# RMS norms of a two-layer diffusion backbone applied to the product instead of the operand, and the latent norms moved into the projection blocks

**Profiler page.** One profiled execution on the slowest core, in us unless ns is written; L12 is line 12 of the kernel. 1 busy time (PEld: TensorE's weight loads), 2 busy tenths in 40 slices (PEclk: granted clock), 3 DMA queues, 4 the chain that ended last, 5 costly groups with the idle time before them and its releaser, 6 DMA issues.

```text
span 3125.3 us, 43418 instructions
## 1 busy us (share of the span) xinstructions
PE 2999.2 (96%) x17065; PEld 2877.9 (92%) x17065; DVE 1491.7 (48%) x1825; ACT 999.6 (32%) x1439; POOL 903.7 (29%) x573
## 2 busy tenths in 40 slices
PE   7999998999999999897999999999989999999999
PEld 7999998999999999796888888787979999999999
DVE  8445555555445554745566556667342222222222
ACT  3111213111111121222777777777131111111111
POOL 0212121222122121112655556667212211121111
PEclk7999998999999999896999999999989999999999
DMA  5222221222122211120000000000201111111112
GB/s 204 96 81 81 81 94 34 81 81 74 60 67 81 87 67 60 60 89 8 8 7 2 7 5 7 8 7 1 108 21 48 41 40 47 40 40 47 40 40 81
DMA packets 45538, 166.69 MB, mean 53 GB/s; under 512 B 5792, under 2 KB 7456, under 8 KB 45216
## 3 DMA queue, kind: packets, MB, share of 16 engines
q1 hardware_dynamic: 44912, 160.89, 15.2%
q10 hardware_dynamic: 560, 4.87, 0.4%
HBM read 156.15 MB, written 9.58 MB: 53 GB/s over the span
## 4 chain that ended last, share of the span: by engine, by line
PE 52%; issue 30%; POOL 14%; DVE 2%; ACT 1%; POOLq 0%; DVEq 0%; ACTq 0%
PE ps L907 52%; POOL p_lo L505 11%; POOL w_lo L489 2%; DVE x L1466 0%; POOL rot L516 0%; POOL q_tok L520 0%; DVE ps L1382 0%; POOL rot L514 0%; PE ps L1002 0%; ACT tmp L592 0%; PE ps L996 0%; DVE tmp L1406 0%; POOLq L504 0%; DVE h_lo L1447 0%; DVE mod_raw L1382 0%
## 5 line engine op out<-in xcount | busy, mean ns | idle before, releaser
L489 POOL TENSOR_TENSOR w_lo<-w_raw,w_hi 128x1024 fp32r<-128x1024 f32 (+2 forms) x190 | 465.4, 2450 | 1882.0 <-ACT w_hi L585 1882.0
L907 PE MATMUL ps<-h_hi,w_hi 128*128 128x384 f32 x2640 | 607.0, 337 | 37.1 <-DVE h_lo L1447 20.3
L907 PE MATMUL ps<-h_lo,w_hi 128*128 128x384 f32 x2640 | 604.1, 336 | 0.0
L907 PE MATMUL ps<-h_hi,w_lo 128*128 128x384 f32 x2640 | 603.2, 336 | 0.0
L907 PEld LDWEIGHTS ps<-h_hi,w_hi 128*128 128x128 f32 x2640 | 473.7, 190 | 42.1 <-issue 30.1
L585 ACT ACTIVATE w_hi<-w_raw 128x1024 fp32r<-128x1024 f32 (+2 forms) x190 | 194.7, 1025 | 956.3 <-PE ps L907 860.5
L907 PEld LDWEIGHTS ps<-h_lo,w_hi 128*128 128x128 f32 x2640 | 475.1, 189 | 0.0
L907 PEld LDWEIGHTS ps<-h_hi,w_lo 128*128 128x128 f32 x2640 | 474.1, 189 | 0.0
L1466 DVE SCALAR_TENSOR_TENSOR x<-ps,mod,x 128x256 f32<-128x256 f32 (+5 forms) x432 | 240.1, 612 | 457.4 <-PE ps L907 455.9
L505 POOL TENSOR_TENSOR p_lo<-p,p_hi 128x512 fp32r<-128x512 f32 (+1 forms) x304 | 389.9, 1297 | 232.6 <-ACT p_hi L830 228.5
L907 PE MATMUL ps<-hid_hi,w_hi 128*128 128x384 f32 x1536 | 348.7, 334 | 0.5 <-DVE x L1466 0.5
(11 more groups left out here) (142 smaller groups left out, 3530.4 us busy)
## 6 DMA issues: line engine op xcount, KB each, us to landing
w_raw<-in_wall_dram SPq DMA_DIRECT2D x174, 512.0 KB, 3.7
mod_raw<-in_mod_rows_dram SPq DMA_DIRECT2D x80, 512.0 KB, 3.5
x<-in_x_t_dram SPq DMA_DIRECT2D x8, 576.0 KB, 8.7
x_spill<-x ACTq DMA_DIRECT2D x1, 4608.0 KB, 13.9
x<-x_spill SPq DMA_DIRECT2D x1, 4608.0 KB, 13.6
out_dram<-x SPq DMA_DIRECT2D x8, 576.0 KB, 2.8
mod_shift<-in_mod_cols_dram SPq DMA_DIRECT2D x8, 512.0 KB, 14.6
mod_scale<-in_scale_rows_dram SPq DMA_DIRECT2D x8, 512.0 KB, 16.5
```

The lines of the kernel that those rows point to most:

```text
L489: pool.tensor_tensor(w_lo[s][:, 0:words], w_raw[s][:, 0:words], w_hi[s][:, 0:words].bitcast(F32), ALU.subtract).then_inc(w_lo_done, 1)
L907: ins = pe.matmul(out, lhs[a], rhs[b](cols), start=first and n == 0, stop=last and n == 2)
```

**Old kernel.**

| what | value |
|---|---|
| time, median of 3 runs | 3128.01 us |
| time of the profiled execution | 3127.27 us |
| its span | 3125.3 us |
| mean granted TensorE clock, share of full speed | 0.971 |
| PE busy (matmul) | 2999.2 us, 96% |
| DVE (VectorE) busy | 1491.7 us, 48% |
| ACT (ScalarE) busy | 999.6 us, 32% |
| POOL (GpSimd) busy | 903.7 us, 29% |
| mean DMA rate | 53 GB/s |

**Task.**

```python
def rmsnorm(x, g):
    return x * rsqrt(mean(x * x, axis=-1) + EPS) * g

# layer 0: mixer = short gated convolution; layer 1: mixer = multi-head latent attention
for i in range(2):
    sh1, sc1, g1, sh2, sc2, g2 = split(silu(cond) @ mod_w[i] + mod_b[i], 6)
    h = rmsnorm(x, norm1_g[i]) * (1 + sc1) + sh1
    x = x + g1 * mixer(h)
    h = rmsnorm(x, norm2_g[i]) * (1 + sc2) + sh2
    x = x + g2 * (square(relu(h @ mlp_w1[i])) @ mlp_w2[i])       # 1024 -> 4096 -> 1024

# inside the attention mixer
q   = rmsnorm(rmsnorm(h @ w_dq, q_norm_g) @ w_uq, qn_g)          # 1024 -> 384 -> 16 heads x 96
ckv, kpe = split(h @ w_dkv, [256]);  ckv = rmsnorm(ckv, kv_norm_g)
k, v = expand(ckv, kpe)                                          # 256 -> 16 heads x (64 + 64)
```

**Change tried.**

- The norms before MLP 0, the attention and MLP 1 no longer stand between the blocks. The high and low halves of x times gain (without the root and without the shift) are written while the block before still runs, tile by tile as that block lets go of h. Two more columns of the operand carry the shift vector, so that the block's product yields its contribution too (`wide`, 386 columns in the third group).
- The sums over the partitions and the spreading of the roots sit inside the first two, interleaved blocks of the next sub-layer. The eviction multiplies by the roots (VectorE), and the shift's product is added as a bias (ScalarE).
- In MLP 0 and 1 that holds for the first chunk; during that chunk's down blocks h is written over with its whole normed form, for the other seven chunks. In the first and the last chunk of MLP 0 the six modulation vectors are worked out in the four up blocks (`AHEAD_MODS`), two after each of the first two.
- The latents' norms are taken inside the projection blocks that follow them. The query units come straight behind the last projection block; the norm of the key/value latents, the turned rotary keys and their vector work lie between the query units.
- In the attention, the product of the probabilities waits for their high half, and only its last matmul waits for their low half.

```diff
...
+AHEAD_MODS = (0, 0, 1, 1, 2, 3)
+ROWS_AHEAD = 3
...
+            def high_tile(n, j):
+
+                for a, z, c in SEGS:
+                    ins = act.activation(h_hi[:, j, a:z], x[:, j, a:z], ACT.Identity, scale=gain[:, n, j, c:c + 1])
+                ins.then_inc(h_hi_done, 1)
+
+            def high_shifts(n):
+
+                shift = shift_of(n)
+                act.activation(h_hi[:, :, N:HN], mod[:, shift:shift + KT, :], ACT.Copy).then_inc(shift_hi, 1)
...
+            def norm_half_out(out):
+
+                C["rms"] += 1
+                act.wait_ge(mean_mm, C["rms"])
+                act.activation(root[:, :], norm_mean, ACT.Sqrt, bias=eps[:, 0:1]).then_inc(mean_root, 1)
+                C["norm"] += 1
+                act.wait_ge(norm_mm, 2 * C["norm"] - 1)
+                act.activation(out[:, 0:NS], ps[:, 6 * BANK:8 * BANK], ACT.Copy).then_inc(norm_half, 1)
+
+            def norm_last_out(out):
+
+                act.wait_ge(norm_mm, 2 * C["norm"])
+                act.activation(out[:, NS:N], norm_tile(NT - 1), ACT.Copy).then_inc(norm_ready, 1)
...
+            def out_blocks(n):
+
+                with act.Fori(0, KT // 2 - 1) as i:
                     L.enter(i, b=2, s=2, acc=2)
                     for k in range(2):
                         split_hi()
                         L.at["s"] += 1
                         stream_square(i * 2 + k, k)
-                    L.leave(KT // 2)
-
-            def chunk(split_last=True, squares=False):
+                    L.leave(KT // 2 - 1)
+                high_shifts(n)
+                split_hi()
+                L.at["s"] += 1
+                stream_square(KT - 2, 0)
+                for j in range(KT - 1):
+                    act.wait_ge(h_free, C["free"] + j + 1)
+                    high_tile(n, j)
+                C["free"] += KT - 1
+                split_hi()
+                L.at["s"] += 1
+                stream_square(KT - 1, 1)
+                high_tile(n, KT - 1)
+                norm_roots()
...
+            def relu_of_product(k):
+
+                L.at["s"] += 1
+                act.wait_ge(stage_free, L.count("s"))
+                for a, z, c in SEGS:
+                    ins = act.activation(tmp[0][:, a:z], tmp[0][:, a:z], ACT.Relu, bias=row_shift[:, k % 2, c:c + 1])
+                ins.then_inc(relu_done, 1)
+                act.wait_ge(relu_done, L.count("hid", -1))
+                act.wait_ge(hid_lo_done, L.count("hid"))
+                act.activation(tmp[1][:, 0:N], tmp[0][:, 0:N], ACT.Square).then_inc(hid_squared, 1)
+                act.wait_ge(hid_squared, k + 1 + C["first"])
...
+            def whole_high(n, j):
+
+                act.wait_ge(t_done, C["t"] + 1)
+                for a, z, c in SEGS:
+                    ins = act.activation(h_hi[:, j, a:z], tmp[j % 2][:, a:z], ACT.Identity,
+                                         bias=mod[:, shift_of(n) + j, c:c + 1])
+                ins.then_inc(h_hi_done, 1)
+                C["t"] += 1
...
+            def token_tiles(s, wide):
+
+                v = stage_ps(s)
+                b0 = (3 * (s % 2) + 2) * BANK
+                return [(v[:, 0, :], 0), (v[:, 1, :], 1), (ps[:, b0:b0 + TB + (NC if wide else 0)], 2)]
+
+            def tile_cols(c, wide):
+                return slice(c * TB, (c + 1) * TB + (NC if wide and c == 2 else 0))
+
...
+            def skewed_blocks(ready, wide=False):


                 for k in range(KT + SKEW):
+                    if wide and k == MEAN_AT:
+                        norm_means()
+                    if wide and k == RMS_AT:
+                        norm_broadcast()
+                    if wide and k == RMS_AT + 1:
+                        norm_last()
                     for n in range(2):
                         t = k - n * SKEW
...
+            def norm_means(n=KT):
+
+                C["acc"] += n
+                pe.wait_ge(acc_done, C["acc"])
+                for t in range(NT):
+                    ins = pe.matmul(norm_mean[:, t:t + 1], tmp[2][:, t * P:(t + 1) * P], ones[:, 0:1],
+                                    start=True, stop=True)
+                ins.then_inc(mean_mm, 1)
+                C["rms"] += 1
+
+            def norm_broadcast():
+
+                pe.wait_ge(mean_inverse, C["rms"])
+                for t in range(NT - 1):
+                    ins = pe.matmul(norm_tile(t), root[:, t:t + 1].to_broadcast([P, P]), ident[:, :],
+                                    start=True, stop=True)
+                ins.then_inc(norm_mm, 1)
+
+            def norm_last():
+
+                C["norm"] += 1
+                pe.wait_ge(norm_half, C["norm"])
+                pe.matmul(norm_tile(NT - 1), root[:, NT - 1:NT].to_broadcast([P, P]), ident[:, :],
+                          start=True, stop=True).then_inc(norm_mm, 1)
...
+                def norm_inside(n):
+                    def at_tile(k):
+                        if k == LAT_MEAN_AT:
+                            norm_means(n)
+                        if k == LAT_RMS_AT:
+                            norm_broadcast()
+                    return at_tile
+
+                def last_first(k):
+                    if k == 0:
+                        norm_last()
+
+                skewed_blocks(h_ready(C["h"]), True)
+                for k in range(2, QT):
+                    h_block(wide=True)
+                h_block(norm_inside(QT), wide=True)
+                h_block(last_first, wide=True)
+                for k in range(QT + 2, QT + CT):
+                    h_block(wide=True)
+                h_block(norm_inside(CT), h_free, True)
                 C["h"] += KT
-                sum_squares(CT)
-
...
+                def first_units(k):

                     for i in range(5):
                         q_unit(k + i, i)
+                        if i == 0:
+                            norm_last()
+                        elif i < 4:
+                            turn_rotary(i - 1)
+                    C["h"] += CT
+                    pe.wait_ge(h_lo_done, C["h"])
                     kv_units(k + 5, 0, QT * 2 * QK)

...
+                    v = [r[:, kt, head * VD:head * VD + P] for r in (v_hi, v_lo)]
+                    pe.wait_ge(p_hi_done, A.count("j", -1))
+                    pe.matmul(out, v[0], p_hi[s][:, 0:n], start=first, stop=False)
+                    pe.matmul(out, v[1], p_hi[s][:, 0:n], start=False, stop=False)
                     pe.wait_ge(p_lo_done, A.count("j", -1))
-                    ins = three([(pv_ps(g, slice(0, P), n), 0)], 0, first, last,
-                                [r[:, kt, head * VD:head * VD + P] for r in (v_hi, v_lo)],
-                                [lambda _, r=r: r[pos % PR][:, 0:n] for r in (p_hi, p_lo)])
-                    ins.then_inc(p_free, 1)
+                    pe.matmul(out, v[0], p_lo[s][:, 0:n], start=False, stop=last).then_inc(p_free, 1)
...
+            def low_shifts(n):
+
+                shift = shift_of(n)
+                C["shift"] += 1
+                dve.wait_ge(shift_hi, C["shift"])
+                dve.tensor_tensor(h_lo[:, :, N:HN], mod[:, shift:shift + KT, :], h_hi[:, :, N:HN].bitcast(F32),
+                                  ALU.subtract)
+
+            def low_tile(n, j):
+
+                C["h"] += 1
+                dve.wait_ge(h_hi_done, C["h"])
+                for a, z, c in SEGS:
+                    ins = dve.scalar_tensor_tensor(h_lo[:, j, a:z], x[:, j, a:z], gain[:, n, j, c:c + 1],
+                                                   h_hi[:, j, a:z].bitcast(F32), ALU.mult, ALU.subtract)
+                ins.then_inc(h_lo_done, 1)
+
+            def norm_inverse():
+
+                C["rms"] += 1
+                dve.wait_ge(mean_root, C["rms"])
+                dve.reciprocal(root[:, :], root[:, :]).then_inc(mean_inverse, 1)
...
             def out_blocks(layer, mods):
+                n, gate = 2 * layer + 1, layer * MODS + 2 * KT
+                norm_gain(n)
...
-                with dve.Fori(0, KT // 2) as i:
+                with dve.Fori(0, KT // 2 - 1) as i:
                     L.enter(i, s=2, m=2 if mods else 0, acc=2)
                     S.enter(i, n=2 if mods else 0)
                     for k in range(2):
                         if mods:
                             mod_next(i * 2 + (5 * KT + k))
-                        residual(i * 2 + k, i * 2 + (layer * MODS + 2 * KT + k))
+                        residual(i * 2 + k, i * 2 + (gate + k))
                         add_square(k)
-                    S.leave(KT // 2)
-                    L.leave(KT // 2)
-
-            def chunk(gate, m0, squares=False):
+                    S.leave(KT // 2 - 1)
+                    L.leave(KT // 2 - 1)
+                if mods:
+                    mod_next(6 * KT - 2)
+                residual(KT - 2, gate + KT - 2)
+                add_square(0)
+                if mods:
+                    mod_next(6 * KT - 1)
+                low_shifts(n)
+                for j in range(KT // 2):
```

(147 more changed lines are left out.)

317 lines of the change are left out of this document (171 added, 146 removed).

**Forecast.** The prediction took TensorE to bound the kernel: 47 us back at the norms, less 8 us, leaves 39 us; plus 10 us and 4 us, sum 53 us. From 3128.01 us it predicted 3075 us, range 3057 to 3098.

**After the run.** New time over old: 0.9876, so faster.

The changed kernel takes 3087.70 us (median of three runs, 3087.58 to 3089.53) against 3128.01 us: a ratio of 0.9876, 95% interval 0.9862 to 0.989. It is faster by about 40 us. The profiled execution took 3089.53 us; its span is 3087.7 us, PE is busy for 2998.0 us of it (97%) and the mean granted clock is 0.980, where it was 0.971.

What follows compares the result with a forecast made beforehand.

Steps and rivals of the forecast that it cites:

- 62 us are lost at three norms, 47 us come back: Norms before MLP 0, attention and MLP 1: TensorE loses about 20, 22 and 20 us; the change returns 47 us.
- TensorE waits some 8 us in the first chunk of MLP 0, for the modulation vectors: First chunk of MLP 0: modulation vectors behind the first two evictions make TensorE wait for free PSUM, some 8 us.
- the way to the other side: In the peeled chunks, VectorE's and ScalarE's longer chains hold TensorE back over 50 us; time 3140 us; slower chance 0.04.
- About 10 us at the latents: Between latent blocks and query units: queries start about 2 us behind the last block; about 10 of 17 us gained.
- 4 us from splitting the wait for the low half of the probabilities, p_lo: In the attention: splitting the wait returns at most 13.0 us; 4 us taken, since GpSimd's own pace remains.
- 53 us: Whole kernel: the predicted total gain, summed over the norms, the modulation wait, the latents and the split wait.

**Why the prediction of 3075 us came near, and where its steps failed.**

The kernel took 3087.70 us, inside the predicted range of 3057 to 3098 us. The direction and the main cause were right: TensorE bounds the kernel, it used to stand at each norm, and the change removed that standing. Measured between the same matmuls, the three norms give back 24.0, 16.0 and 22.9 us, 62.9 us together. With the sums and roots put ahead of the blocks again, and h still written early, the kernel took 3116.04 us, 30 us more than the changed one, and the three stretches grew by 28.7 us. So somewhat less than half of the gain at the norms comes from the sums standing inside a running block; the rest is, by subtraction, the operand being ready beforehand.

That the number came near is in part luck. The gains were 21.1 us larger than forecast (15.9 at the norms, 2.9 at the latents, 2.3 in the attention), and 33.5 us of cost were not in the sum (18.7 in the first chunks beyond the 8 us, 14.8 where blocks that read h run slower).

- *62 us are lost at three norms, 47 us come back.* Under-sized, by reading too narrow a stretch. The stall did not end where the first blocks started: before the change TensorE began them at a low clock (0.80 from 2314 to 2324 us, in MLP 1) and, in both MLPs, waited once more, 2.9 us, for the low half of weights. From the last matmul ahead of a norm to the first of the down blocks MLP 0 took 78.88 us before, for four blocks that run in 49.9 us. The loss at the three norms was 82 us, and what the change keeps is about 19 us, half of it at the norm before the attention, where a wait for weights of 3.2 us is left. The sums and the spreading inside a block were priced well: 4 us forecast, 3.9 us measured at the norm before the attention.
- *TensorE waits some 8 us in the first chunk of MLP 0, for the modulation vectors.* This step failed. The down blocks of the first chunks take 18.9 us longer in MLP 0 and 7.8 us longer in MLP 1, 26.7 us together. The prediction named the rewriting of h, by which h takes its whole normed form for the other seven chunks, only as the way to the other side, and had no term for it in its sum. Its cost is on VectorE: most of three tiles of it, 9.7 us, stand in front of the first residual, which frees the PSUM that TensorE needs; there TensorE waited 11.2 us in MLP 0 and 5.8 us in MLP 1. With the rewrite cut to a few columns MLP 1 lost 7.5 us of its stall and MLP 0 9.2 us, and the kernel took 3071.84 us against about 3086 us. The 9.7 us left in MLP 0 are not there in MLP 1, whose first chunk differs in having no modulation vectors. So the 8 us may have been a fair price for that part alone, but no run took the vectors out.
- *About 10 us at the latents.* The right mechanism, slightly under-sized: 12.9 us from the second latent block to the first query unit. The key units did not give it back (82.82 against 82.87 us from there to the first product with v).
- *4 us from splitting the wait for the low half of the probabilities, p_lo.* The right mechanism, under-sized: 6.3 us. With the single wait put back the attention alone took 6.9 us more.
- *What no step had.* Every block that reads h became slower, 12.64 us instead of 12.48 us, because two more columns made the tiles of h 4616 bytes apart instead of 4608. With the columns and the distance taken back (which leaves out the shift's contribution) the blocks ran in 12.48 us and the kernel took 3073.63 us, 12 us less; with the distance alone changed to 4640 bytes they ran in 12.57 us. Over 110 blocks it is about 17 us gross; where TensorE waits for VectorE anyway it costs nothing.

In sum: 62.9 + 12.9 + 6.3 = 82.1 us won, 26.7 us given back in the first chunks and 14.8 us in stretches where the blocks of h run slower, 3.0 us of scatter at the start. That leaves 37.6 us, the 37.6 us between the two spans. The main cause of the outcome is the removed standing at the norms, 62.9 us; the main reason why it is 40 us and not 53 us or more is VectorE's load in the two first chunks, 26.7 us, together with the distance of the tiles, 14.8 us.

**What to carry to other kernels.**

When a stall between two stages is taken away by deferred work, price that work on the engine that frees PSUM, above all where it stands ahead of an eviction: here some 25 us of it in each of two chunks cost 9.2 and 7.5 us. Spreading it once, with two tiles behind each of two evictions, gained 2.8 us in one chunk and 0.8 us in the other, and in the second the wait only moved to a later eviction. When columns are added to an operand that a tight loop reads, compare the time per matmul of the loop before and after, as busy shares stay at 100% while each matmul gets slower. And measure a stall from the last undisturbed matmul before it to the first one behind it at full pace, for here the low clock and the late weights came after the gap.

**What the runs showed of the hardware.**

The distance of the tiles matters to TensorE although each matmul reads 384 elements in a row: 12.48 us for a block of 72 matmuls at 4608 bytes, 12.57 us at 4640 bytes and 12.64 us at 4616 bytes, at full clock and with no other wait.

A VectorE operation with two inputs in SBUF took twice as long and more when it began while GpSimd was writing a low half of the weights. In the timeline of the changed kernel, in MLP 1, the same operation on one tile (two instructions) takes 1.55 us alone and 3.25 us beside GpSimd's 2.37 us:

```profile
2335.22 1.55 DVE L1692 SCALAR_TENSOR_TENSOR tmp<-x,gain,rstd 128x1024 f32<-128x1024 f32 x2
...
2339.26 2.37 POOL L518 TENSOR_TENSOR w_lo<-w_raw,w_hi 128x1024 fp32r<-128x1024 f32 x1 [8.55 <-ACT w_hi L614]
2339.72 3.25 DVE L1692 SCALAR_TENSOR_TENSOR tmp<-x,gain,rstd 128x1024 f32<-128x1024 f32 x2
```

GpSimd ends at 2341.63, and VectorE ends 1.34 us later, which is about its own time: it had waited. The Trainium skill, page "SBUF — State Buffer", section "SBUF: two separate sides", says that GpSimd and a VectorE operation with two SBUF inputs share a pair of ports by an exclusive lock, held for a whole instruction. By that rule, the trace agrees: 1.9 us of waiting and then the operation alone. VectorE's load in the first chunks is thus larger than the sum of its instructions alone: of the vector products of one modulation vector in MLP 0, one took 3.44 us with GpSimd at work and the next 1.22 us. Of each modulation vector's first product there are 80 in the run: 51 began beside such an operation and took 2.95 to 3.44 us, the other 29 took 1.22 to 1.24 us.
